# Six small outputs gathered in one tile, two stores moved ahead, value tokens turned one group later, in a hybrid decoder step on eight cores

## What was changed

Pool, conv state, the new keys, the chunk values and both log factors go to one tile `small` of 120 columns (480 bytes a partition), filled by GpSimd; one store writes it at gate group 8, where there were seven. The store of the own keys moves to the values' group, that of the values to the group `("va", 1)`. In the table of steps the two turns of the value tokens (`vt`) move from gate group 0 to the end of gate group 1, behind the decay rows (`R`, `Rs`), and `mix` from gate group 2 to 3. The host takes the outputs out of the one tensor.

```diff
@@ -97,6 +97,12 @@
 
 D_NEW, D_TOT, D_PG, D_END, ND = NSLOT, NSLOT + 1, NSLOT + 2, NSLOT + 2 + NPG, NSLOT + 3 + NPG
 FAR = NSLOT - 2
+
+_SMO = [("ssd_conv", 6 * 2 * CV), ("pool", 2 * 2 * PH), ("k_new", 2 * NQ), ("chunk_v", 2 * NQ), ("logf", NH), ("logf_new", NH)]
+SMO, SMON = {}, 0
+for _n, _w in _SMO:
+    SMO[_n] = slice(SMON, SMON + _w)
+    SMON += _w
 CST, CSTN = {}, 0
 for _n, _w in _CST:
     CST[_n] = (CSTN, _w)
@@ -147,8 +153,8 @@
 
 
 STEPS_AT = {GI["va", 1]: [("vsq",)], GI["z", 0]: [("fdt",)], GI["u", 0]: [("kc", 0), ("kc", 1)], GI["u", 1]: [("vsum",)],
-            GI["q", 0]: [("suffix",)], GATE0: [("rows", 0), ("rows", 1), ("rows", 2), ("vt", 0), ("vt", 1)],
-            GATE0 + 1: [("R", 0), ("R", 1), ("Rs",)], GATE0 + 2: [("mix",), ("xb", 0)]}
+            GI["q", 0]: [("suffix",)], GATE0: [("rows", 0), ("rows", 1), ("rows", 2)],
+            GATE0 + 1: [("R", 0), ("R", 1), ("Rs",), ("vt", 0), ("vt", 1)], GATE0 + 2: [("xb", 0)]}
 _gate_steps = [[("st", _j - 1), ("xb", _j)] for _j in range(1, FAR)]
 _gate_steps += [[("st", FAR - 1), ("xb", FAR), ("cb", FAR), ("pool",)], [("xb", FAR + 1), ("cb", FAR + 1)],
                 [("ssdy", FAR), ("xb", NSLOT), ("cb", NSLOT)], [("ssdy", FAR + 1), ("fary",)], [("ssdsy",)], [("sc", 0)],
@@ -156,6 +162,7 @@
                 [("sc", 2)], [("pv", 0), ("nm", 2)], [("tp", 2)], [("sc", 3)], [("stp",), ("nm", 3)], [("tp", 3)],
                 [("pv", 1)], [("spv",)], [("yt",)]]
 assert len(_gate_steps) < 4 * KD - 3, len(_gate_steps)
+_gate_steps[0] = _gate_steps[0] + [("mix",)]
 _gate_steps[2] = _gate_steps[2] + [("qp",), ("kb", 0), ("kp", 0)]
 _gate_steps[8] = _gate_steps[8] + [("kb", 1), ("kp", 1)]
 _gate_steps[14] = _gate_steps[14] + [("kp", 2)]
@@ -256,7 +263,7 @@
     q_o = sb(top, "q_o", [P, 2, O])
     q_s = sb(top, "q_s", [P, 2, NSM])
     q_z = sb(top, "q_z", [P, NH, P])
-    x_state = sb(top, "x_state", [P, 6, 2, CV])
+    small = sb(top, "small", [P, SMON])
     x_hist = sb(top, "x_hist", [P, 6, CV])
     k_pg = sb(top, "k_pg", [P, NPG, 256])
     fd = [sb(top, f"fd{n}", [P, NSLOT + 1, 8]) for n in range(6)]
@@ -378,6 +385,7 @@
         return pv[rows, PV[name] + n:PV[name] + n + 1]
 
     ident = const("ident")
+    x_state = small[:, SMO["ssd_conv"]].rearrange("p (b n c) -> p b n c", b=6, n=2)
 
 
     def prj(job):
@@ -543,25 +551,18 @@
             if g == GATE0:
                 sp.dma_start(h0T[:, :, :], a["h0T"]).then_inc(sem("ld_h0"), 16)
                 sp.dma_start(smask[:, :], a["smask"]).then_inc(sem("ld_mask"), 16)
-            if g == GATE0 + 8:
+            if kind == ("v",):
                 sp.wait_ge(sem("k_scaled"), 4)
-                store(o["k"][:, :, 0:P], kT[:, :, SEQ - P:SEQ])
-                store(o["k"][:, :, P:P + NQ], kT[:, :, KEYS - NQ:KEYS])
+                store(o["k"], kT[:, :, SEQ - P:SEQ])
+            if kind == ("va", 1):
                 prj_drained(sp, ("v", NSLOT - 1))
                 sp.wait_ge(sem("v_sum"), 2 * NQUAD - 1)
                 store(o["v"][0:P, :], V[:, NSLOT - 1, :])
                 store(o["v"][P:P + NQ, :], V[0:NQ, NSLOT + NPG, :])
-                sp.wait_ge(sem("fdt_done"), 1)
-                store(o["logf"][0:P, :], fd[2][:, NSLOT - 1, 0:NH])
-                store(o["logf"][P:P + NQ, :], fd[2][0:NQ, NSLOT, 0:NH])
-                sp.wait_ge(sem("va_done"), 2)
-                store(o["chunk_v"], va[:, :, VAW - NQ:VAW])
-                for b in range(2):
-                    prj_drained(sp, ("pool", b))
-                store(o["pool"][:, :, 0, :], p_ext[:, :, EP - PH:EP])
-                store(o["pool"][:, :, 1, :], p_ext[:, :, PW - PH:PW])
+            if g == GATE0 + 8:
                 sp.wait_ge(sem("x_stated"), 6)
-                store(o["ssd_conv"], x_state[:, :, :, :])
+                sp.wait_ge(sem("small_out"), 6)
+                store(o["small"], small[:, :])
             if g == RESIDUAL_AT:
 
                 sp.wait_ge(sem("ssd_y"), 2)
@@ -1961,6 +1962,20 @@
                 sig(g_.tensor_copy(q_s[r, b, h * SMALL:(h + 1) * SMALL], q_o[r, b, 0:SMALL]), "qs_done")
                 gp.wait_ge(sem("qs_done"), h + 1)
 
+        def small_outputs():
+
+            gp.wait_ge(sem("fdt_done"), 1)
+            gp.wait_ge(sem("va_done"), 2)
+            gp.wait_ge(sem("k_scaled"), 4)
+            gp.wait_ge(sem("small_zeroed"), 1)
+            state = small[:, SMO["pool"]].rearrange("p (b n c) -> p b n c", b=2, n=2)
+            for n, end in ((0, EP), (1, PW)):
+                sig(g_.tensor_copy(state[:, :, n, :], p_ext[:, :, end - PH:end]), "small_out")
+            for name, src in (("k_new", kT[:, :, KEYS - NQ:KEYS]), ("chunk_v", va[:, :, VAW - NQ:VAW])):
+                sig(g_.tensor_copy(small[:, SMO[name]].rearrange("p (b n) -> p b n", b=2), src), "small_out")
+            sig(g_.tensor_copy(small[:, SMO["logf"]], fd[2][:, NSLOT - 1, 0:NH]), "small_out")
+            sig(g_.tensor_copy(small[0:NQ, SMO["logf_new"]], fd[2][0:NQ, NSLOT, 0:NH]), "small_out")
+
         def mask_mix():
             gp.wait_ge(sem("ld_mix"), 16 * 4)
             gp.wait_ge(sem("ld_cst"), 16)
@@ -2035,6 +2050,7 @@
 
             if h == 0:
                 prj_drained(gp, ("q", 1))
+                gp.wait_ge(sem("small_out"), 6)
             else:
                 aux_filled(gp, ("cb", NSLOT))
             sig(g_.memset(key_parts(h)[1][other_rows(h), :].bitcast(F32), 0.0), "k_zeroed")
@@ -2043,6 +2059,8 @@
         for x in (c_ext, p_ext, q_s):
             sig(g_.memset(x[:, :, :], 0.0), "zeroed")
         sig(g_.memset(fd[0][:, NSLOT, :], 0.0), "fd_zeroed")
+        sig(g_.memset(small[:, :], 0.0), "small_zeroed")
+        gp.wait_ge(sem("small_zeroed"), 1)
         for c in range(NCH):
             tree(c)
             if c == 0:
@@ -2072,6 +2090,7 @@
                 pool_windows()
             elif kind == ("q", 1):
                 small_queries()
+                small_outputs()
             elif kind[0] == "br":
                 merge(kind[1])
             elif kind == ("out", KD - 1):
@@ -2097,8 +2116,8 @@
                "state_ssd", "state_ffn_conv", "norm1_g", "w_in", "cm_norm_g", "cm_ws", "cm_b", "pool_w", "pool_scale",
                "fox_bf", "ssd_conv_w", "ssd_conv_b", "ssd_dt_bias", "ssd_a_log", "ssd_d", "ssd_norm_g", "w_branch",
                "w_out", "norm2_g", "ffn_up", "ffn_conv_w", "ffn_conv_b", "ffn_down", "final_norm_g"]
-OUTPUTS = {"y": [P, KD, O], "k": [P, 2, P + NQ], "v": [P + NQ, 256], "logf": [P + NQ, NH], "chunk_v": [P, 2, NQ],
-           "pool": [P, 2, 2, PH], "ssd_conv": [P, 6, 2, CV], "ssd": [P, 2, 2, P], "ffn_conv": [P, 2 * NFF, 2, FH]}
+OUTPUTS = {"y": [P, KD, O], "k": [P, 2, P], "v": [P + NQ, 256], "small": [P, SMON], "ssd": [P, 2, 2, P],
+           "ffn_conv": [P, 2 * NFF, 2, FH]}
 
 
 def core_constants(core):
```

More of the change, by code:

```diff
@@ L2234, in tokens @@
         return m.transpose(2, 1, 0).reshape(m.shape[2], -1)
+    for m in got:
+        m.update({n: m["small"][:, SMO[n]] for n in SMO})
+        for n, shape in (("ssd_conv", (P, 6, 2, CV)), ("pool", (P, 2, 2, PH)), ("k_new", (P, 2, NQ)), ("chunk_v", (P, 2, NQ))):
+            m[n] = m[n].reshape(shape)
     last = got[-1]
@@ L2251 @@
         prompt([t[O_OWN:] for t in y]), np.stack([t[:NQ] for t in y]),
-        prompt([t[:P].reshape(P, *heads) for t in k])[None],
+        prompt([t.reshape(P, *heads) for t in k])[None],
         prompt([m["v"][:P].reshape(P, *heads) for m in got])[None],
-        prompt([m["logf"][:P] for m in got])[None],
-        np.stack([t[P:].reshape(NQ, *heads) for t in k])[None],
+        prompt([m["logf"] for m in got])[None],
+        np.stack([tokens(m["k_new"]).reshape(NQ, *heads) for m in got])[None],
         np.stack([m["v"][P:].reshape(NQ, *heads) for m in got])[None],
-        np.stack([m["logf"][P:] for m in got])[None],
+        np.stack([m["logf_new"][:NQ] for m in got])[None],
         np.stack([tokens(m["chunk_v"]) for m in got])[None],
```

## The program it belongs to

```python
h = rmsnorm(x, g1); proj = h @ w_in      # a_uv, pool, q k v, f, z, xbc, dt, 4 gates
y_a = u * chunk_spatial_mix(va, cm_ws, cm_b)
y_b = multiscale_pool(pool_seq)[:, -L:]  ; new_pool = pool_seq[:, -15:]
y_c = forgetting_attention(q, k, v, logf)
y_d = rmsnorm(ssd(silu(conv(xbc)), dt) * silu(z))
x = x + (sum_i sigmoid(gate_i) * (y_i @ w_branch_i)) @ w_out
x = x + (silu(g) * u) @ ffn_down         # g, u = conv3(rmsnorm(x) @ ffn_up)
# outputs: y, k, v, logf, chunk_v = va, pool, ssd_conv = last 3 tokens of xbc, ssd, ffn_conv
```

## Baseline

| | |
|---|---|
| time, median of 3 | 398.76 us |
| profiled execution: time, span of the slowest core | 399.7 us, 397.6 us |
| spans of cores 0 to 7 | 397.4, 396.4, 396.7, 397.2, 397.6, 396.3, 396.1, 395.2 us |
| busy share TensorE, VectorE, ScalarE, GpSimd | 96%, 48%, 37%, 20% |
| chain that ended last: TensorE, ScalarE, VectorE, DMA | 84%, 6%, 3%, 3% |
| DMA packets, of them under 512 bytes | 25578, 4836 |

### One profiled run, no edit

The page is one execution under the profiler, slowest core; times in us unless marked ns, Lnnn a source line. Parts: engine busy times, 40 slices in busy tenths (PEclk is TensorE's granted clock), DMA queues, the critical chain, the costliest instruction groups (busy, mean ns, idle before and its releaser), DMA issues.

```text
span 397.6 us, 7806 instructions; the slowest of 8 cores (395.2 to 397.6 us)
## 1 busy us (share of the span) xinstructions
PE 381.3 (96%) x3119; PEld 369.8 (93%) x3119; DVE 190.4 (48%) x460; ACT 148.9 (37%) x313; POOL 80.0 (20%) x138
## 2 busy tenths in 40 slices
PE   8889999999998899998999999999999999999993
PEld 8889999999997899987799989999999999999993
DVE  1695647786034662545773303324666666630002
ACT  2964214532179523451562216035333333331110
POOL 0165331387011480020000004520000000000001
PEclk9899999999999999999999999999999999999998
DMA  7996011036038664678785547999999999989951
GB/s 203 315 293 226 0 55 53 3 114 152 2 115 227 218 197 149 188 79 223 202 230 185 177 159 227 296 271 280 281 286 289 292 266 305 284 287 296 291 192 55
DMA packets 25578, 79.15 MB, mean 199 GB/s; under 512 B 4836, under 2 KB 7016, under 8 KB 25416
## 3 DMA queue, kind: packets, MB, share of 16 engines
q1 hardware_dynamic: 25112, 77.93, 65.5%
q0 software_dynamic: 288, 0.53, 0.6%
q10 hardware_dynamic: 144, 0.21, 0.1%
HBM read 77.43 MB, written 1.23 MB: 198 GB/s over the span
## 4 chain that ended last, share of the span: by engine, by line
PE 84%; ACT 6%; DVE 3%; DMA 3%; issue 2%; POOLq 0%; SPq 0%; POOL 0%; ACTq 0%; DVEq 0%
PE ps_pj L607 36%; PE ps_pj L1030 10%; PE ps_pj L589 7%; PE ps_pj L591 7%; PE ps_pj L590 7%; PE ps_aux L595 4%; PE ps_pj L962 3%; PE ps_pj L953 3%; DMA x_in<-in_xT 3%; PE ps_y L595 2%; PE ps_st L595 1%; PE ps_aux L871 1%; PE ps_aux L782 1%; DVE w_lo L1377 1%; ACT w_hi L1065 1%
## 5 line engine op out<-in xcount | busy, mean ns | idle before, releaser
L607 PE MATMUL ps_pj<-h_own,w_raw 128*128 128x134 f32 (+2 forms) x672 | 83.8, 279 | 4.3 <-ACT zs L1131 1.8
L607 PEld LDWEIGHTS ps_pj<-h_own,w_raw 128*128 128x128 f32 x672 | 79.9, 189 | 7.2 <-issue 6.6
L607 PE MATMUL ps_pj<-h,w_raw 128*128 128x134 f32 x704 | 81.0, 277 | 0.0
L607 PEld LDWEIGHTS ps_pj<-h,w_raw 128*128 128x128 f32 x704 | 80.8, 189 | 0.0
L589 PE MATMUL ps_pj<-h_hi,w_hi 128*128 128x344 f32 (+2 forms) x160 | 52.3, 327 | 3.5 <-DVE h_lo L1385 2.2
L591 PE MATMUL ps_pj<-h_hi,w_lo 128*128 128x344 f32 (+2 forms) x160 | 51.1, 319 | 0.0
L590 PE MATMUL ps_pj<-h_lo,w_hi 128*128 128x344 f32 (+2 forms) x160 | 51.0, 319 | 0.0
L1260 ACT ACTIVATE cvt<-up,pv 128x134 f32<-128x134 f32 x44 | 21.9, 499 | 51.4 <-DVE up L1734 51.4
L1030 PE MATMUL ps_pj<-acts,w_raw 128*128 128x132 f32 x352 | 39.9, 276 | 0.0
L1030 PEld LDWEIGHTS ps_pj<-acts,w_raw 128*128 128x128 f32 x352 | 39.8, 190 | 0.0
L589 PEld LDWEIGHTS ps_pj<-h_hi,w_hi 128*128 128x128 f32 x160 | 30.7, 192 | 4.4 <-issue 2.4
(11 more groups left out here) (298 smaller groups left out, 571.1 us busy)
## 6 DMA issues: line engine op xcount, KB each, us to landing
w_raw<-in_wstream SPq DMA_DIRECT2D x132, 512.0 KB, 5.4
x_in<-in_xT SPq DMA_DIRECT2D x6, 688.0 KB, 9.5
w_raw<-in_w_v SPq DMA_DIRECT2D x1, 1056.0 KB, 12.8
cst<-in_cst SPq DMA_DIRECT2D x1, 540.0 KB, 8.8
x<-in_x_own SPq DMA_DIRECT2D x1, 536.0 KB, 6.5
out_y<-h SPq DMA_DIRECT2D x1, 335.0 KB
sel_in<-in_sel SPq DMA_DIRECT2D x1, 294.8 KB
wsT<-in_wsT SPq DMA_DIRECT2D x1, 256.0 KB, 5.8
```

Source lines behind the costliest of these rows:

```text
L607: last = mm(dst, raw_of(g)[:, k, :], x[:, k, :], start=k == 0, stop=k == KD - 1)
```

## A guess before measuring

TensorE was taken to bound the kernel, so its stalls are paid at the end. From 398.76 us, 0.6 us came off for the merged store and 1.4 us on for two turn waits: 399.6 us, range 398.2 to 400.5 us.

## Timing with the edit

New time over old: 1.0067, so slower.

The changed kernel takes 401.4 us (median of 5, 400.61 to 402.3) against 398.76 us; the ratio is 1.0067, 95% interval 1.0047 to 1.0086, or 2.6 us more. The prediction was 399.6 us, from 398.2 to 400.5, so the time lies outside its range. When the last two experiments ran, most executions, those of the kernel before too, were in a second state of the chip that took over 420 us; the times given there are those of the others.

The account below looks back on a forecast made before the run.

Parts of the forecast that it names:

- the direction that followed from it: Whole kernel: slower, 399.6 us against 398.76 us; chance of slower by over 0.2% was 0.44.
- way to the other side: Stores delay every core's transfers, turns wait only for the first buffer: 1.6 us off, 0.6 us on; faster, chance 0.22.
- 398.76 - 0.6 + 1.4: Whole kernel: earlier time, less 0.6 us for the stores, plus 1.4 us for two waits at the value turns: 399.6 us.
- the slowest core decides: At 184 us core 4 would gain 1.6 us but core 3 only 0.2 us, so the slowest core gains about 0.6 us.
- a stand of TensorE at 184 us: Mid-group, no semaphore: 1.6 us on core 4, 0.2 us on core 3; read as instruction fetch behind tiny packets, mostly removed.

Follow-up runs that it names:

- the last two experiments: Changed kernel with 4 and 2 matmuls of ones ahead of the turns: median 400.67 us; changed kernel with only first turn behind decay rows: 399.67 and 399.92 us.

## Review

### Why the prediction was wrong

The main cause of the slowdown is the place of the two value turns right behind the decay rows. With the order of steps alone moved and every store as before, the kernel took 402.06 us, 1.0080 times the kernel before (interval 1.0052 to 1.0107), some 3 us more; with the order put back and every store changed it took 398.82 us, 0.9986 times. The loss has two parts. The first is TensorE's waits for PSUM buffers, 0.92 + 0.63 = 1.55 us on each core. The second is a fall of TensorE's clock from 2.4 to 1.2 GHz behind them, on four of the eight cores in the profiled execution, which costs each 1.5 to 1.7 us more; together 3.1 to 3.2 us on a core that is hit. The three slowest cores of that execution, at 399.6, 400.0 and 400.3 us, are among the four.

- *That TensorE bounds the kernel here and a stall of it reaches the end.* Right. With both turns put behind the next gate group's matmuls, where VectorE's drains hide behind 2.07 us of work, the kernel took 399.29 us, 1.0001 times the kernel before; with only the first turn left behind the decay rows, and so one wait of 0.92 us, it took 399.67 and 399.92 us.
- *That the turns would wait about 0.8 and 0.6 us for the buffers of the first two decay rows (R0 and R1), 1.4 us on every core.* Right in mechanism and nearly in size: 0.92 and 0.63 us, on all eight cores, and so is the direction that followed from it. (The forecast's way to the other side, 397.8 us, put the first wait alone at 0.6 us where its own reading gave 0.8 us.)
- *That nothing else follows from these waits: 398.76 - 0.6 + 1.4.* This is the step that failed. The sum took a wait to cost its length and had no term for the clock. With the measured sizes in its two terms it would give 398.76 - 0.4 + 1.55 = 399.9 us; the 1.5 us from there to 401.4 us is as much as the fall cost a core. Two waits close together, with 0.63 us of work between them, also cost clock: on core 7 the gate group behind them lasted 3.37 us where core 4 took 1.99 us, at a granted clock of 0.50. That the waits bring it about is shown by putting work in their place. With 4 and 2 matmuls of ones ahead of the turns, and these starting within 0.1 us of where they had, no core's clock fell, and the stretch from the decay rows to the mix went back from 10.04 to 8.42 us on the slowest core. Its seven executions took 400.4 to 401.2 us, median 400.67, those of the changed kernel 400.6 to 402.3 us, median 401.4. The two overlap, so what the clock cost is read from the stretch. With 7 and 4 of them, 2.5 us of work in place of 1.55 us of waits, the clock held too and the time was 401.03 us, no more than that of the changed kernel, for 1.0 us more on the path.
- *That the slowest core decides.* Right, and it makes the second part worse: the cores that fell were 0, 5, 6, 7 in the changed kernel's profile and 0, 4, 6 in that of the kernel with the order alone moved, so with eight cores some were hit in both. Not each of them is the last: core 5 of the changed kernel had come to the decay rows 1.7 us earlier than core 7 (142.82 against 144.56 us) and ended 2.0 us ahead of it.
- *That one small store in place of seven scattered ones gives 0.6 us, by removing a stand of TensorE at 184 us.* The size fits what was measured, 0.4 us between medians, but the interval, 0.9971 to 1.0002, holds no change too. So the 0.6 us may be near by luck, and the reason isn't shown: the stand was 1.6 us on core 4 and up to 1.2 us on four others, it was gone with the new stores, and it was also gone with the old stores and the new order, where TensorE came to that place 3.8 us later on core 4. Whether instructions were fetched late behind the small packets, as the prediction read it, stays open.

The Trainium skill, "TensorE: Matmul & The Clock Gate", section "A second HAM failure mode: psum-queue depth-cycling", tells of a bf16 kernel that cycles through PSUM banks and in which TensorE is idle for short moments between its groups of matmuls, often enough that its clock goes back and forth between the two levels. The trace here, with f32 matmuls, agrees in kind: three PSUM buffers in turn, two waits of less than 1 us each, and a clock of 0.50 behind them, once on each core that was hit.

### What to carry to other kernels

Where steps share PSUM buffers in turn, count back along the order of the steps to the one whose buffer a step takes (three places ahead here). If that one has only just been filled, the step waits for its drain, unless independent matmuls that last as long stand between; here the 2.07 us of one gate group were enough. A wait of TensorE should be priced twice, once by its length and once by what the clock may do behind it, above all where two come close together. The slowest of the eight cores decides, and in both profiles with the two waits three or four cores were hit. In a profile look at the instruction counts and the granted clock, not at the busy share: a TensorE at half clock shows as fully busy.

### What the runs showed of the hardware that was not expected

Two idle times of 0.92 and 0.63 us were followed by the lower clock of 1.2 GHz on 4 of 8 cores in one profile and 3 of 8 in another. A single one of 0.92 us at the same place was followed by it on none of 8, and none of 8 fell where the matmuls of ones filled the time, in either of two kernels. The clock stayed low until 150 to 151.3 us, although TensorE worked without a break from the second wait on. Matmuls of constants whose results nobody reads thus bought back time, 1.6 us on the slowest core's stretch, by doing nothing but keeping TensorE at work.

The length of the longest wait doesn't settle it. TensorE also stands once for 1.8 us, at about 128 us, on every core of every kernel here, and the clock stays at 1.00 behind it. This is core 6 of the changed kernel, which fell 18 us later behind the two shorter waits (first its timeline, with the idle time in brackets; then two stretches of 2 us, with the granted clock third from the end):

```profile
129.58 4.67 PE L608 MATMUL ps_pj<-h_own,w_raw 128*128 128x150 f32 x35 [1.77 <-ACT zs L1132]
...
128.00:130.00 2.00, 0.42 (x3) 0.45 (x4) 1.79 (x7) 1.97 (x3) 0.00 (x0) 1.00 0.92 293
130.00:132.00 2.00, 2.00 (x18) 2.00 (x17) 0.00 (x1) 1.97 (x6) 1.43 (x8) 1.00 0.20 80
```

Nor is the kernel before free of falls: cores 3 to 6 stood for 2.0 to 2.7 us at about 10 us and were at 0.50 or 0.51 from 12 to 14 us, while the other four, whose longest wait there was 1.6 us, kept 1.00. In the changed kernel a core kept it behind 2.0 us at the same place.
